# Root factors behind the products, inputs in two halves, and the second modulation as TensorE products in a transformer block on eight cores

### What does this kernel compute?

```python
def rmsnorm(x, g):
    y = xf * lax.rsqrt(jnp.mean(xf * xf, axis=-1, keepdims=True) + EPS)
    return (y * g.astype(jnp.float32)).astype(x.dtype)
...
def modulate(h, shift, scale):
    return h * (1.0 + scale) + shift
...
        mod = jax.nn.silu(c) @ w_mod[layer] + b_mod[layer]
        mod_c = jax.nn.silu(c_ctx) @ w_mod[layer] + b_mod[layer]
        sh1, sc1, gt1, sh2, sc2, gt2 = jnp.split(mod[:, None, :], 6, axis=-1)
        sh1c, sc1c, gt1c, sh2c, sc2c, gt2c = jnp.split(mod_c, 6)
        u = modulate(rmsnorm(x, g_pre_mix[layer]), sh1, sc1)
        uc = modulate(rmsnorm(h_c, g_pre_mix[layer]), sh1c, sc1c)
        y, y_c = token_mixer(u, uc, cos, sin, ctx_out, w_in[layer], ...)
        x = x + gt1 * rmsnorm(y, g_post_mix[layer])
        u = modulate(rmsnorm(x, g_pre_ffn[layer]), sh2, sc2)
        x = x + gt2 * rmsnorm(swiglu(u, w_ffn_in[layer], w_ffn_out[layer]), g_post_ffn[layer])
```

### What was edited?

The inputs are loaded in two halves, behind the four chunks of the scale and the latent weights; the shift chunks come behind them. Each half is scaled by `scale1` without the root factor and without the shift, and split at once. The reciprocal root multiplies the products instead: per token column when `kv` leaves PSUM (VectorE), per token row when a latent tile does (ScalarE, `rcol`). The shift passes through the products in two extra columns (`pads`) and one extra product tile (`shift`), and is added behind them. The columns of the second modulation are products on TensorE, two chunks per head of attention, with the eight products of a chunk written to four groups of 32 partitions; the four partial rows go through DRAM and are added on VectorE (`modrow`). The partial sums on VectorE and the selector go.

```diff
-    add(("xstat",))
-    for c in range(2 * D // CW):
-        add(("mod1", c), (0, 1, 2, 3, 7))
-        if c == 4:
-            for i in range(3):
-                add(("xss", i), (4, 5, 6))
-        if c == 6:
-            add(("wck",))
-    add(("modT",), (7,))
-    add(("u",))
-    for t in range(NTILE):
-        add(("ckv", t), A)
-        if t < EARLY:
-            add(("part", t))
-        if t == 7:
-            add(("mod2", 0), C)
+    W6 = (2, 3, 4, 5, 0, 1)
+    for c in range(SC, 2 * SC):
+        add(("mod1", c), C)
+    add(("modT", 1), C)
+    add(("wck",))
+    for k in range(KD):
+        add(("xa", k))
+    for i in range(2):
+        add(("xss", i), (i,))
+    add(("rst", 0))
+    add(("ckv", 0), W6)
+    add(("rcol", 0), C)
+    for k in range(KD):
+        add(("xb", k))
+    add(("rc", 0))
+    for t in range(1, HALF):
+        add(("ckv", t), W6)
+    for i in range(2, 4):
+        add(("xss", i), C)
+    add(("rst", 1))
+    for c in range(SC):
+        add(("mod1", c), C)
+        if c == 0:
+            add(("lat", 0))
+            add(("lat", 1))
+        add(("ckv", HALF + c), W6)
+        add(("lat", 2 + c))
+        if c == 1:
+            add(("rcol", 1), C)
+            add(("rc", 1))
+    add(("modT", 0), C)
+    add(("pads",))
+    add(("ckv", NTILE - 1), W6)
+    add(("shift",), C)
+    add(("vk", 0))
+    for t in range(2 + SC, NTILE):
+        add(("lat", t))
+    add(("qraw", 0), C)
+    for a in range(2):
+        add(("base", a), C)
+    add(("qraw", 1), C)
+    add(("latb",))
     add(("ckvn",))
-    add(("vk", 0))
-    add(("qraw", 0), C)
-    add(("mod2", EARLY - 1), C)
-    add(("qraw", 1), C)
     add(("taps",))
...
+        add(("mod2", 2 * h), C)
...
+        add(("mod2", 2 * h + 1), C)
...
-            for k in range(KD):
-                sp.dma_start(xu[:, k], xg[:, k]).then_inc(s_xk[k], 16)
+            sp.dma_start(wck_raw[:], wck.rearrange("p (k n) -> p k n", k=KD)).then_inc(s_wck, 16)
+            for a, half in enumerate(HALVES):
+                for k in range(KD):
+                    sp.dma_start(xu[:, k, half], xg[:, k, half]).then_inc(s_xk[a][k], 16)
...
+                elif kind == "mod2":
+                    j = key[1]
+                    drained(sp, key)
+                    sp.dma_start(d_part[j], mst[0:P:GRP, j % 2]).then_inc(s_mst[j % 2], 16)
+                elif kind == "modrow":
+                    for q in range(2):
+                        sp.wait_ge(s_mst[q], 16 * NROW // 2)
+                    sp.dma_start(brow4[:], d_part).then_inc(s_brow, 16)
                     sp.dma_start(brow[:], b_mod[:, 2 * D:].rearrange("o (a n) -> (o a) n", a=NROW)).then_inc(s_brow, 16)
...
+                elif kind in ("xa", "xb"):
+                    k = key[1]
+                    a = 0 if kind == "xa" else 1
+                    n, half = a * KD + k, HALVES[a]
+                    act.wait_ge(s_xk[a][k], 16)
+                    if n >= 4:
+                        if n - 4 < KD - 1:
+                            act.wait_ge(s_xsq, n - 4 + 1)
+                        elif n - 4 == KD - 1:
+                            filled(act, ("xss", 1))
+                        else:
                             act.wait_ge(s_acc, max(k - 4, 1))
-                        act.activation(sqb[k % 4], xu[:, k], ACT.Square).then_inc(s_sq, 1)
-                elif kind == "xss":
-                    i = key[1]
+                    act.activation(sqb[:, n % 4, 0:half.stop - half.start], xu[:, k, half], ACT.Square).then_inc(s_sq, 1)
+                    act.wait_ge(s_scale1, 1)
+                    for c, cut in PARTS[a]:
+                        ins = act.activation(x_hi[:, k, cut], xu[:, k, cut], ACT.Copy, scale=scale1[:, k, c:c + 1])
+                    ins.then_inc(s_xhi, 1)
+                elif kind == "rst":
+                    a = key[1]
                     use(LN_EXP)
...
+                    for i in range(2):
+                        w = (XA, XB)[a] // 2
+                        b = filled(act, ("xss", 2 * a + i))
+                        at = HALVES[a].start + i * w
+                        act.activation(rst[:, at:at + w], ps[:, b, 0:w], ACT.Ln, bias=eps[:, 0:1], scale=1.0 / D).then_inc(s_read[b], 1)
+                    for i in range(2):
+                        drained(act, ("xss", 2 * a + i))
+                    act.activation(rst[:, HALVES[a]], rst[:, HALVES[a]], ACT.Exp, scale=-0.5).then_inc(s_rst, 1)
+                elif kind == "lat":
                     t = key[1]
-                    b = filled(act, key)
-                    act.activation(ctok[:, t], ps[:, b, 0:CKW], ACT.Copy)
-                    if t:
-                        drained(act, ("ckv", t - 1))
-                    act.activation(cjunk[:, 0:CKV], ps[:, b, 0:CKV], ACT.Square, accum_out=stat[:, t:t + 1]).then_inc(s_read[b], 1)
+                    drained(act, ("rcol", t // HALF))
+                    b = filled(act, ("ckv", t))
+                    act.activation(ctok[:, t], ps[:, b, 0:CKW], ACT.Copy, scale=rcol[:, t:t + 1]).then_inc(s_read[b], 1)
...
-                    b = filled(act, key)
-                    if c == 0 and m >= 1:
-                        act.wait_ge(s_conv, m)
-                    act.activation(craw[:, XCH * c:XCH * (c + 1)], ps[:, b, 0:XCH], ACT.Copy).then_inc(s_read[b], 1)
+                    drained(act, key)
+                    of = kvb[:, m % 2]
+                    at = slice(X0 if c == 0 else XCH * c, XCH * (c + 1))
+                    if c == 0:
+                        act.activation(craw[:, CTX], craw[:, CTX], ACT.Identity, bias=of[:, 1:2])
+                        at = slice(CTX.stop, XCH)
+                    act.activation(craw[:, at], craw[:, at], ACT.Identity, bias=of[:, 0:1]).then_inc(s_craw, 1)
                 elif kind == "sil":
...
+                elif kind in ("xa", "xb"):
+                    k = key[1]
+                    a = 0 if kind == "xa" else 1
+                    if a and k:
+                        dve.wait_ge(s_sq, KD + k + 1)
                         if k == 1:
-                            dve.tensor_tensor(acc, sqb[0], sqb[1], ALU.add).then_inc(s_acc, 1)
+                            dve.tensor_tensor(acc[:], sqb[:, 0, 0:XB], sqb[:, 1, 0:XB], ALU.add).then_inc(s_acc, 1)
                         else:
                             dve.wait_ge(s_acc, k - 1)
-                            dve.tensor_tensor(acc, acc, sqb[k % 4], ALU.add).then_inc(s_acc, 1)
+                    dve.wait_ge(s_scale1, 1)
+                    dve.wait_ge(s_xhi, a * KD + k + 1)
+                    if a:
+                        own.mark(dve.tensor_scalar(uo[:, k], xu[:, k, OWN_X], scale1[:, k, 0:1], None, ALU.mult))
+                    if a:
+                        own.wait()
+                    for c, cut in PARTS[a]:
+                        ins = dve.scalar_tensor_tensor(out=x_lo[:, k, cut], in0=xu[:, k, cut], scalar=scale1[:, k, c:c + 1],
+                                                       in1=x_hi[:, k, cut].bitcast(F32), op0=ALU.mult, op1=ALU.subtract)
+                    ins.then_inc(s_xlo, 1)
...
+                elif kind == "latb":
+                    for a in range(2):
+                        drained(dve, ("base", a))
+                    for t in range(NTILE - 6, NTILE):
+                        drained(dve, ("ckv", t))
+                    for a, tiles in ((1, slice(0, NCTX)), (0, slice(NCTX, NTILE))):
+                        n = tiles.stop - tiles.start
+                        dve.tensor_tensor(ctok[:, tiles], ctok[:, tiles], latbase[:, a:a + 1].broadcast_to([P, n, CKW]), ALU.add).then_inc(s_lat, 1)
+                elif kind == "kv":
+                    m, c = key[1:]
                     b = filled(dve, key)
...
+                    if m == 0 and c == 0:
+                        dve.wait_ge(s_rst, 2)
+                    at = 0
+                    if c == 0:
+                        own.mark(dve.tensor_copy(kvb[:, m % 2], ps[:, b, 0:2]))
+                        at = X0
+                    dve.tensor_tensor(craw[:, XCH * c + at:XCH * (c + 1)], ps[:, b, at:XCH], rst[:, XCH * c + at:XCH * (c + 1)],
+                                      ALU.mult).then_inc(s_read[b], 1)
...
-                elif kind == "part":
-
-                    j = key[1]
-                    if j >= 2:
-                        filled(dve, ("mod2", j - 2))
-                    for k in range(KD):
-                        for a in range(2):
-                            w = slot(("mod", 8 + 2 * j + a))[:, k * CW:(k + 1) * CW]
-                            if k == 0:
-                                landed(dve, ("mod", 8 + 2 * j + a))
-                                own.mark(dve.tensor_scalar(part[:, j % 2, a], w, scb[:, k, 0:1], None, ALU.mult))
-                            else:
-                                dve.wait_ge(s_dve, own.n - 1)
-                                own.mark(dve.scalar_tensor_tensor(out=part[:, j % 2, a], in0=w, scalar=scb[:, k, 0:1],
```

(161 more changed lines are left out.)

170 lines of the change are left out of this document (69 added, 101 removed).

### Where does the old version spend its time?

One profiled execution on the slowest core, in us unless ns is written; L12 is line 12 of the kernel. 1 busy time (PEld: TensorE's weight loads), 2 busy tenths in 40 slices (PEclk: granted clock), 3 DMA queues, 4 the chain that ended last, 5 costly groups with the idle time before them and its releaser, 6 DMA issues.

```text
span 765.4 us, 9681 instructions; the slowest of 8 cores (755.6 to 765.4 us)
## 1 busy us (share of the span) xinstructions
PE 655.6 (86%) x3618; PEld 533.3 (70%) x3618; DVE 453.9 (59%) x723; ACT 312.8 (41%) x510; POOL 130.8 (17%) x116
## 2 busy tenths in 40 slices
PE   5392999979999998998786889999989765899896
PEld 1131999858888883455554579998877635899785
DVE  0449845596866651236479722677533557788864
ACT  0534732624143525533453533321211035676753
POOL 0032000111111120122089320122211002000000
PEclk9786999978888887899977999999999888799989
DMA  8993073055656433152410046321244287499980
GB/s 259 324 327 137 1 220 110 1 176 168 189 156 193 137 79 114 33 160 82 91 39 0 11 90 210 111 84 42 79 170 152 109 300 269 164 340 337 343 309 28
DMA packets 50496, 117.52 MB, mean 154 GB/s; under 512 B 16816, under 2 KB 35428, under 8 KB 39188
## 3 DMA queue, kind: packets, MB, share of 16 engines
q1 hardware_dynamic: 49876, 113.77, 46.6%
q0 software_dynamic: 288, 2.62, 1.0%
q10 hardware_dynamic: 288, 0.52, 0.2%
HBM read 108.99 MB, written 7.42 MB: 152 GB/s over the span
## 4 chain that ended last, share of the span: by engine, by line
PE 64%; DVE 12%; DMA 11%; ACT 7%; issue 5%; SPq 0%; DVEq 0%; ACTq 0%
PE ps L1887 14%; PE ps L1794 12%; DMA slots<-wring 10%; PE ps L1810 6%; PE ps L1865 5%; PE ps L2095 4%; PE ps L1826 3%; PE ps L1801 3%; PE ps L1942 2%; PE ps L1790 2%; PE ps L2063 2%; DVE xu L1340 2%; PE ps L1841 2%; PE ps L1961 2%; PE ps L1975 2%
## 5 line engine op out<-in xcount | busy, mean ns | idle before, releaser
L1734 DVE TENSOR_TENSOR wlo<-slots,whi 128x2048 fp32r<-128x2048 f32 x36 | 82.4, 2292 | 25.6 <-ACT whi L1267 25.2
L1267 ACT ACTIVATE whi<-slots 128x2048 fp32r<-128x2048 f32 x37 | 70.8, 1918 | 27.4 <-DMA slots<-wring 16.5
L1826 PE MATMUL ps<-whi,mT 128*128 128x256 f32 x416 | 78.4, 290 | 3.7 <-issue 1.5
L1887 PE MATMUL ps<-x_hi,wvk 128*128 128x434 f32 x192 | 74.9, 390 | 0.0
L1887 PE MATMUL ps<-x_lo,wvk 128*128 128x434 f32 x192 | 73.8, 384 | 0.0
L1887 PE MATMUL ps<-x_hi,slot_lo 128*128 128x434 f32 x192 | 73.7, 384 | 0.0
L1826 PEld LDWEIGHTS ps<-whi,mT 128*128 128x128 f32 x416 | 66.5, 197 | 4.5 <-issue 2.6
L919 POOL TENSOR_TENSOR t<-craw,cBk 128x1280 f32<-128x1280 f32 x8 | 29.1, 3637 | 191.4 <-DVE craw L1437 191.4
L1826 PE MATMUL ps<-wlo,mT 128*128 128x256 f32 x208 | 59.7, 287 | 0.0
L1841 PE MATMUL ps<-slots,scb 128*2 128x256 f32 x128 | 33.6, 430 | 22.8 <-DMA slots<-wring 22.8
L1561 DVE SCALAR_TENSOR_TENSOR QK<-slots,scb,QK 128x256 f32<-128x256 f32 x112 | 45.0, 480 | 0.0
(11 more groups left out here) (270 smaller groups left out, 1373.2 us busy)
## 6 DMA issues: line engine op xcount, KB each, us to landing
slots<-wring SPq DMA_DIRECT2D x85, 1024.0 KB, 7.7
xu<-xg SPq DMA_DIRECT2D x8, 651.0 KB, 22.4
d_U<-Ub SPq DMA_DIRECT2D x13, 256.0 KB, 2.5
Ul<-d_U SPq DMA_DIRECT2D x13, 256.0 KB, 3.5
vld<-d_vt SPq DMA_DIRECT2D x13, 256.0 KB, 4.4
m<-d_mod POOLq DMA_DIRECT2D x1, 2048.0 KB, 9.4
wck_raw<-wck SPq DMA_DIRECT2D x1, 1216.0 KB, 25.9
d_vt<-levels SPq DMA_DIRECT2D x4, 256.0 KB, 6.6
```

Of the source, the lines that this page charges most:

```text
L1267: act.activation(whi[n % NHI][:], w, ACT.Copy).then_inc(s_hi, 1)
L1734: dve.tensor_tensor(wlo[n % NLO][:], slot(SPLITS[n]), whi[n % NHI][:].bitcast(F32), ALU.subtract).then_inc(s_lo, 1)
L1826: mm = pe.matmul(ps[:, b, c * CW:(c + 1) * CW], stationary[:, x, k], w[y][:, k], start=(k == 0 and m == 0), stop=(k == KD - 1 and m == 2))
L1887: mm = pe.matmul(ps[:, b, 0:XCH], w[y][:, k], (x_hi, x_lo)[x][:, k, XCH * c:XCH * (c + 1)], start=(k == 0 and n == 0), stop=(k == KD - 1 a ...
```

### How long did it take before?

| what | us |
|---|---|
| median of 3 runs | 781.3 (768.7 to 789.51) |
| profiled execution, its own time | 767.29 |
| profiled span, slowest core | 765.4 |
| TensorE, VectorE, ScalarE, GpSimd busy | 655.6, 453.9, 312.8, 130.8 |
| VectorE partial products (L1561, 112 of them) | 45.0 |
| selector products from 150 to 290 us (L1995, 24 of them), idle ahead of them | 8.0, 5.2 |
| rounding of the latent weights (L1005) | 2.2 |
| DMA in the first 20 us (a rate, GB/s) | 261 |

### What did the forecast say?

TensorE was taken to bound the attention projection and convolution stages, something else the start. From 781.3 us, 22 (start) and 8 (convolution stage) were subtracted and 6 (attention) added: 757 us, range 736 to 783.

### Faster or slower?

The kernel now needs 1.2% more time.

| | before | after |
|---|---|---|
| median, us (8 runs each) | 772.85 (766.95 to 789.51) | 780.64 (774.42 to 786.53) |
| profiled span, slowest core | 765.4 | 775.9 |
| spans of the eight cores | 755.6 to 765.4 | 751.7 to 775.9 |

The ratio is 1.0116, with an interval from 1.0066 to 1.0166: 1.2% slower on this chip. Some executions of either kernel are longer by some per cent, with the four cores of one die at a lower clock than the others; the ratios leave these out, the medians in the table do not. So the change gave next to nothing on one chip and cost 1.2% on the other, and the question is where the lead of its start went.

What follows compares the result with a forecast made beforehand.

Steps and rivals of the forecast that it cites:

- The start: Before the first convolution product: only four scale chunks stand in front, so that product comes near 98 us, not 120; 22 us won.
- The convolution stage: Convolution stage: the selector products and the wait ahead of them leave, winning about 8 us.
- Attention: Attention: 128 added products overlap (6 in 10), take about 13 us and mostly fit TensorE's idle time; 6 us lost.
- The forecast's own way to a slower kernel: Attention products run one after another, stretching it by 34 us; the start gives only 15: 792 us.
- The base: Whole kernel: the time before the change, 781.3 us, from which the forecast's gains and losses were counted.

### Why the forecast of 757 us failed

The change was forecast at 757 us from 781.3; it took 780.64 against 772.85 for the kernel before, 1.2% longer, and on another chip 0.2% shorter. The main cause is the second modulation among the heads of attention: what its chunks wait for, and make others wait for, gave back the lead of the new start. With it left out the kernel took 745.63 us, 0.9726 of the kernel before; on the same chip, with it in place and only half of its products left out, 0.9977: 2.5%, some 19 us. Over half of that is two waits in the order of the transfers: with both removed the kernel took 750.57 us, beside 762.08 for the changed kernel on the same chip (a third one), 11.5 us less.

**The start: right.** 22 us were forecast, because after the change only the scale chunks stand in front of the inputs. The first convolution product came at 94.8 us instead of 119.4, 24.6 us sooner. Two of the statements behind it were slips. All 2,048 columns of shift and scale stood in front before, not 1,024. And the 16 product instructions that took 6.21 us were one chunk, not two; the start came out right because the products did overlap, and each of the four scale chunks only waited for its own load.

**The convolution stage: wrong, by 12 us on the first chip.** 8 us were to be won as the selector products, which added up the second modulation there, left; 3.9 us were lost (the lead went from 24.6 to 20.7 us). What the sum left out is that work once hidden behind the latent products now stands behind the last of them: the shift is added to the latents only after their last product, so their squares, normalisation and the query's convolution come one after the other from 91.5 to 116.6 us, and TensorE, which had one pass of `kv` to do, ran dry (13.39 us busy from 100 to 120 us). The granted clock fell earlier, too: before, the first 26 us of this stage (119 to 145 us) ran at 1.00; after the change 0.82 was granted from 100 us on. On another chip the stage took 153.3 us instead of 162.7, at 0.96 instead of 0.80 from 160 to 250 us, so the low clock cannot be put down to the change alone; how much of the 12 us is the clock's no run separates.

**Attention: the step that failed.** It was said that 128 products, if they overlap, take about 13 us and mostly fit into TensorE's idle time, at a loss of 6 us. They did overlap, but the loss was 24.4 us: 15.6 between the first decay product and the last product of attention, 8.8 between that and the first level product. The products took 17.9 us of TensorE (17.2 on another chip; medians). That 13 us was no further off is luck: 128 products are 256 instructions, 16 to a chunk, so the price used, 6.56 us for 16, makes 105 us and a quarter of it 26; but that row stood at a granted clock of 0.54, and at 1.00 a chunk took 3.62 us, a quarter of 16 of which is 14.5. And they did not go into the idle time: TensorE's idle time in attention was 22.2 us before and 20.3 us after (from the medians of the eight cores). The forecast's own way to a slower kernel needed products that run one after another; they did not, and attention stretched all the same. What the products bring with them was:

- a store for every chunk, with only two buffers to leave from. The first store stood behind the gather of the inverse and a weight load on the one queue and took 8.77 us; ScalarE stood still for 6.3 us at the first head, and TensorE for 4.9 behind it. With four buffers that wait was gone and attention took 140.9 us instead of 145.2. The time, 0.9943 of the kernel before instead of 0.9978, was taken on another chip and is not clear of noise.
- a slot for every chunk. Before, the weights of the output gates were in the four slots when attention ended. Now the last chunks held the slots until the end of the heads, the loads could only be queued behind the spread of the inverse, and TensorE waited for weights, 4.2 to 8.7 us on the eight cores. With the chunks finished two heads sooner the hand-over from attention to the level products fell from 26.4 to 18.5 us (16.5 before the change) and the time to 0.9879.
- TensorE's own time. With half of the products left out attention was 1.6 us shorter and the time did not move (0.9977 against 0.9978, on two chips). With both cures, four buffers and the chunks finished two heads sooner, attention is still 4.9 us longer than without any second modulation (139.7 against 134.8 us, on two chips); that is left for the products, their copies and their transfers together, and no run separates them.

With both cures the kernel took 750.57 us, 0.9842 of the time before: the two waits are worth 1.4% together. That is still half of the forecast gain (757 of 781.3 is 0.969), and even with the second modulation left out the ratio was 0.9726; so the sum was too large without the waits too, and the convolution stage and the 4.9 us are where the rest is to be looked for.

The Trainium skill, in "DMA: Bandwidth & Descriptors", section "Anatomy of one DMA — SWDGE (gpsimd) path", says of transfers that GpSimd issues that "any semaphore wait happens on the issuing sequencer before dispatch". The traces show the same for SyncE: the store of the inverse's first half was finished at 409.9 us and left at 440.3 (medians), while SyncE waited for a chunk ahead of it in its list.

**The base.** 781.3 us was the median of 3 runs that spread by 20 us; 8 runs gave 772.85. The likeliest value so began 8 us too high. That 780.64 us lies inside the range of 736 to 783 us is luck of that base: beside 772.85 us it is a loss.

**Left open:** why the slowest cores of the first chip took 775.9 and 770.0 us at clocks of 0.876 and 0.879, beside 0.89 to 0.91 on the others, and why the ratio of the same two kernels was 1.0116 on one chip and 0.9978 on another. Over the whole run the changed kernel was granted 0.90 there, as the kernel before, and 0.93 on the other chip, where the kernel before had 0.91. No run separates the change from the chip there.

### What carries over to other kernels?

Work moved into another engine's idle time brings its buffers, its stores and its place in the queue of transfers; ask what each of them will now stand behind, and who held the slot before. Where one queue serves everything in program order, put a load ahead of any step that waits, by freeing its slot sooner, and give a small store that goes out behind a large gather or load more than two buffers: it landed with the load ahead of it. And run the changed kernel again beside its experiments: here two chips differed by 1.4% in the ratio itself, as much as the effects.

### What did the runs show of the hardware?

Products of 32 columns written to four column groups ran side by side. At a granted clock of 1.00, a chunk's 16 instructions started one by one from 18.83 to 22.07 us before, about every 0.216 us, and the chunk took 3.62 us; after the change four start at a time at the same pace, and the chunk at 58.20 us took 1.07 us (a chunk of TensorE's products in each trace):

```profile
L1841 PE MATMUL ps<-slots,scb x16: 379/379/379, 18.8 to 22.1; 128*2 128x256 f32 x16
```

```profile
L1899 PE MATMUL ps<-slots,scb x16: 379/379/403, 58.2 to 58.9; 128*32 128x256 f32 x16
```

The Trainium skill, in "TensorEngine Tiling (Array Packing)", section "Theoretical Speedup", gives up to 4 times for a dimension of 32 or less; the trace agrees, with 3.4 times for one chunk from its first start to its last end.

The first chunk of either kernel took longer, 6.19 us before and 1.94 us after, 3.2 times. Most of its instructions took 634 ns instead of 379, as in one chunk of attention at a granted clock of 0.50 (378.84 us, slowest core); so they ran as at the lower of TensorE's two levels, 1.2 GHz, although the clock row reads 1.00 for them. The first chunk and that of attention:

```profile
L1899 PE MATMUL ps<-slots,scb x16: 603/634/636, 9.5 to 10.8; 128*32 128x256 f32 x16
```

```profile
L1899 PE MATMUL ps<-slots,scb x16: 634/634/636, 378.8 to 380.1; 128*32 128x256 f32 x16
```
